# Column copies and column additions of a mixture-of-experts stage: unrolled groups of eight against inner device loops of eight

## The chip, the cores and the metric

The kernel runs on one core of a Trainium2 chip, in one launch. The metric is the device time of that core in microseconds. The median of three runs of the kernel before is 1713.27 us (1712.4 to 1713.66). One execution was taken with the hardware profiler; its own time was 1714.72 us, and the profile shows a span of 1713.0 us in it.

## The reference

One layer of a trunk over 512 tokens of width 1024: two attention-like branches, a cross attention, then a mixture of 32 experts with the four best per token, then a last normalisation. The stage that is changed is the mixture:

```python
logits = ht @ w_router + b_router
top_val, top_idx = lax.top_k(logits, 4)
gate = softmax(top_val)
...
hc  = xb @ w1[e] + b1[e]                 # rows of one expert: 1024 -> 2048
glu = minimum(hc[..., :D_FF], 7.0)
lin = clip(hc[..., D_FF:], -7.0, 7.0)
act = glu * sigmoid(1.702 * glu) * (lin + 1.0)
y   = act @ w2[e] + b2[e]                # 1024 -> 1024
...
out = segment_sum(y * gate, token)       # every token: the sum over its four experts
x = x + out
```

All is float32. One expert has 8 MB of `w1` and 4 MB of `w2`, so the 32 experts are 384 MB of weights, read once.

## The kernel before

The first 700 us or so are the dense part (projections, attention, router); it isn't touched. After it the tokens stand as columns: `h_cols` holds the normalised tokens (128 partitions x 8 rows of features per token column), `acc_t` the same layout for the sum that becomes the output.

**Experts.** They are taken in the order of how many tokens they have. The expert at an even place has room for 96 tokens (g = 3 groups of 32), the one at an odd place for 64 (g = 2). Two experts make a pair, `CYCLE = (3, 2)`. For expert n the work passes through the engines so:

- TensorE finds the token numbers (`index`), DVE writes them as integers to a row `tok_row` (L1433) and keeps a copy in `tok_acc` (L1445).
- The columns of these tokens are gathered out of `h_cols` into `x_t`: ACT copies the first half, 16g columns (L989), POOL the other half (L497).
- TensorE: `up` (L1990), 8 weight chunks of 1 MB; DVE `swiglu` first half (L1536); ACT the silu (L1004); DVE second half (L1540); TensorE turns the result (`act_turn`, L1955), ACT keeps it (L1009); TensorE `down` (L2016), 4 chunks of 1 MB; ACT scales (L1017); TensorE turns it (`y_turn`, L1936); ACT keeps the columns in `y_cols` (L997).
- The columns are added into `acc_t` at their token's place: DVE adds the first 32g-32 columns, POOL the last 32 (L509 on both). For the last but one expert in order (NE-2) DVE adds 48 and POOL 48.

**How a group of eight columns runs.** A TENSOR_LOAD brings eight token numbers into registers (L489). Then, for each column, one fused register instruction computes the address (the order lists it as ISA, the trace as FUSED_REGOPS), and one copy or addition follows. All groups of one expert stand in the program one after the other.

**Loops and order.** TensorE's program is unrolled over all experts. ACT, POOL and DVE have an outer device loop over pairs (L1061, L707, L1567) with the first and last experts outside of it. In the program those bodies are 197 (ACT), 340 (POOL) and 258 (DVE) instructions long. SP refills 18 weight slots of 1 MB in a loop (L531), each when TensorE has used it. Every engine works through its program in order; semaphores tie them: `x_act` and `x_pool` (columns copied, awaited by `up`), `acc_done` and `acc_pool` (columns added by DVE and POOL, awaited by the next additions, by ACT's L997, and at the end by TensorE's `tile_back(1)`, L1941).

On DVE one turn of the loop is: add the columns of expert p-2, then `swiglu` of expert p, then the row and the choice of later experts. On ACT: silu, scale, keep, keep the columns, then copy the columns for the expert after next. For expert 1 the copies come ahead of the silu of expert 0 in ACT's program; for expert NE-2 the additions come ahead of `swiglu` of the last expert in DVE's program.

Of the kernel before, what the change touches and what calls it, by code (L numbers as in the profile page):

```python
# [15 lines left out]
ALU = mybir.AluOpType  # L16
ACT = mybir.ActivationFunctionType
# [7 lines left out]
T = 512  # L25
# [8 lines left out]
NE = 32  # L34
# [6 lines left out]
GR = 3  # L41
# [43 lines left out]
def groups(p):  # L85

    return GR if p < 2 else CYCLE[p % 2]
# [80 lines left out]
def layer_kernel(nc, x, mem, w_in, w_sb_o, w_ret_o, w_mix_out, w_cq, w_ckv, w_co,  # L168
# [7 lines left out]
    with ExitStack() as ctx:  # L176
# [91 lines left out]
        acc_t = view(4096, KT, T)  # L268
# [8 lines left out]
        at = 12928  # L277
# [14 lines left out]
        at = 12 * CAP  # L292
# [27 lines left out]
        def m_(a, n):  # L320
            return moe[:, a:a + n]

        def x_t(g, b):
            return m_(1024 - 1024 * b, KT * 32 * g).rearrange("p (k n) -> p k n", k=KT)

        h_cols = w_(8192, KT * T).rearrange("p (k n) -> p k n", k=KT)
        tok_row, tok_acc = ([buf[0:1, at + CAP * b:at + CAP * b + CAP].bitcast(U32) for b in range(2)]
                            for buf, at in ((moe, 768), (spare, 960)))
        y_cols = spare[:, 0:GR * 256]
# [11 lines left out]
        def held(s):  # L341
# [57 lines left out]
        yt_made, yt_kept, acc_done, acc_pool, acc_step, acc_zero, row_kept = (  # L399
            sem(n) for n in ("yt_made", "yt_kept", "acc_done", "acc_pool", "acc_step", "acc_zero", "row_kept"))  # L400
        rows_saved, back_done, over_used = (sem(n) for n in ("rows_saved", "back_done", "over_used"))
        found_out, spread_done, now_ready = (sem(n) for n in ("found_out", "spread_done", "now_ready"))
        row_ready, x_act, x_pool = (sem(n) for n in ("row_ready", "x_act", "x_pool"))
# [83 lines left out]
        def load_tokens(engine, row, s):  # L487

            return nc.values_load_multi_w_load_instructions(  # L489
                row[:, s:s + 8], engines=[engine], min_val=0, max_val=T - 1,  # L490
                skip_runtime_bounds_check_because="the row is clamped to the last token when it is written")[1]

        def copy_tokens(engine, copy, b, g, lo, hi):

            for s in range(lo, hi, 8):
                for i, token in enumerate(load_tokens(engine, tok_row[b], s)):
                    ins = copy(x_t(g, b)[:, :, s + i:s + i + 1], h_cols[:, :, bass.ds(token, 1)])  # L497
            return ins

        def add_columns(engine, add, row, g, lo, hi, wait=None):  # L500

            columns = y_cols[:, 0:g * 256].rearrange("p (h j s n) -> p s h j n", h=2, j=g, s=4)
            for s in range(lo, hi, 8):
                for i, token in enumerate(load_tokens(engine, row, s)):
                    if wait is not None and s + i:
                        wait(s + i)
                    at = acc_t[:, :, bass.ds(token, 1)].rearrange("p (s h) n -> p s h n", h=2)
                    j, n = divmod(s + i, 32)
                    ins = add(at, at, columns[:, :, :, j, n:n + 1], ALU.add)  # L509
                    if wait is not None and s + i < hi - 1:  # L510
                        ins.then_inc(acc_step, 1)
            return ins
# [90 lines left out]
        def _(pool):  # L603
# [69 lines left out]

            bias_of(sel_now, 0)
            def copy_part(b, g):
                copy_tokens(mybir.EngineType.Pool, nc.gpsimd.tensor_copy, b, g, 16 * g, 32 * g).then_inc(x_pool, 1)

            def add_rows(n, g, b, first=None):
                pool.wait_ge(row_kept, n + 1)
                pool.wait_ge(yt_kept, n + 1)  # L680
                pool.wait_ge(acc_done, n)
                pool.wait_ge(acc_pool, n)
                pool.sem_inc(bias_turn, 1)
                add_columns(mybir.EngineType.Pool, nc.gpsimd.tensor_tensor, tok_acc[b], g,
                            32 * g - 32 if first is None else first, 32 * g).then_inc(acc_pool, 1)

            pool.wait_ge(row_ready, 2)
            copy_part(1, groups(1))
# [32 lines left out]
            n = pool.value_load(n_over, min_val=0, max_val=OVER)  # L721
            with pool.If(n > 0):

                with pool.Fori(0, OVER) as j:
                    with pool.If(j < n):
                        b = pool.value_load(table[0:1, bass.ds(j, 1)], min_val=0, max_val=OB - 1)
# [9 lines left out]
        def _(act):  # L736
# [85 lines left out]
            for step in range(len(UNITS) + 3):  # L822
                if step < len(UNITS):
                    p, kb = UNITS[step]
                    n = T - P * kb
# [4 lines left out]
                    b = 2 * (step % RING)  # L830
# [6 lines left out]
                if 2 <= step < len(UNITS) + 2:  # L837
# [5 lines left out]
                    b = 2 * (u % RING)  # L843
# [134 lines left out]
            for t in range(TT):  # L978
                ins = nc.scalar.activation(gate[:, t, :], top[:, t, 0:TOPK], ACT.Exp, bias=names["nmax"][:, t:t + 1],
                                           accum_out=names["gsum"][:, t:t + 1])  # L980
# [5 lines left out]
            act.preload_act_table_set("silu_and_others")  # L986

            def copy_part(b, g):
                copy_tokens(mybir.EngineType.Activation, lambda out, in_: nc.scalar.activation(out, in_, ACT.Copy), b, g, 0, 16 * g).then_inc(x_act, 1)  # L989

            def y_cols_keep(n, g, over=False):
                act.wait_ge(yt_made, n + 1)
                act.wait_ge(acc_done, n)
                if not over:
                    act.wait_ge(acc_pool, n)
                act.sem_inc(bias_turn, 1)
                nc.scalar.activation(y_cols[:, 0:g * 256].rearrange("p (h n) -> p h n", h=2), ps[:, 6:8, 0:g * P], ACT.Copy).then_inc(yt_kept, 1)  # L997

# [76 lines left out]
            n = act.value_load(n_over, min_val=0, max_val=OVER)  # L1075
# [22 lines left out]
        def _(dve):  # L1098
# [62 lines left out]
            for step in range(len(UNITS) + 3):  # L1161
                if step < len(UNITS):
                    p, kb = UNITS[step]
                    n = T - P * kb
                    b = 2 * (step % RING)
# [3 lines left out]
                if step < len(UNITS):  # L1169
# [7 lines left out]
                    for hh in range(2):  # L1177
                        high, low = soft_parts(hh, kb)
                        ins = nc.vector.tensor_tensor(low, z[:, hh, :], high, ALU.subtract)
# [260 lines left out]
            def keep_row(n, g, b, added=None):  # L1440

                dve.wait_ge(row_ready, n + 1)
                if added is not None:
                    dve.wait_ge(acc_pool, added)
                nc.vector.tensor_copy(tok_acc[b][:, 0:32 * g], tok_row[b][:, 0:32 * g]).then_inc(row_kept, 1)  # L1445

            def now(n, g, used=None):
# [7 lines left out]
            def add_rows(n, g, b, last=None):  # L1455

                dve.wait_ge(row_kept, n + 1)
                dve.wait_ge(yt_kept, n + 1)
                dve.wait_ge(acc_done, n)
                dve.wait_ge(acc_pool, n)  # L1460
                dve.sem_inc(bias_turn, 1)
                add_columns(mybir.EngineType.DVE, nc.vector.tensor_tensor, tok_acc[b], g, 0,
                            32 * g - 32 if last is None else last).then_inc(acc_done, 1)

            key, shift = names["key"], names["shift"]
            chain(nc.vector.scalar_tensor_tensor(key, names["cnt"], float(NE), iota[:, 0:NE], ALU.mult, ALU.subtract))
# [109 lines left out]
            last = expert_at(NE - 1)  # L1576
# [13 lines left out]
            n = dve.value_load(n_over, min_val=0, max_val=OVER)  # L1590
# [49 lines left out]
        def _(pe):  # L1640
# [152 lines left out]
            for h in range(1, HEADS + 1):  # L1793
                if h < HEADS:
                    retention_scores(h)
                if h >= 1:
                    g = h - 1
# [171 lines left out]
            def up(n, g, sel, first=False, over=None, between={}):  # L1969

                if not first:
                    pe.wait_ge(x_act, n)
                    pe.wait_ge(x_pool, n)
                    pe.wait_ge(s_ready, n)
                    pe.wait_ge(lin_ready, n)
                pe.wait_ge(sel_ready, sel)
                for j in range(g):
                    for s in range(4):
                        ins = nc.tensor.matmul(ps[32 * s:32 * s + 32, j, :], sel_now, b_in[:, s, :, :], start=True, stop=False,  # L1979
                                               tile_position=(0, 32 * s), skip_group_check=True)  # L1980
                if first:
                    ins.then_inc(sel_used, 1)
                xt = x_t(g, 0 if over is not None else n % 2)
                for k in range(KT):
                    if first:
                        pe.wait_ge(xt_kept, k + 1)
                    w = chunk_in(None if over is not None else up_chunk(n, k), over, k).rearrange("p (g s n) -> p s g n", g=2, s=4)
                    for j in range(g):
                        for s in range(4):
                            ins = nc.tensor.matmul(ps[32 * s:32 * s + 32, j, :], xt[:, k, 32 * j:32 * j + 32], w[:, s, :, :],  # L1990
                                                   start=False, stop=(k == KT - 1), tile_position=(0, 32 * s), skip_group_check=True)
                    ins.then_inc(w_used, 1)
                    if k in between:
                        between[k]()
# [67 lines left out]
            def tile_back(t):  # L2062
                if t == 0:
                    pe.wait_ge(s_ready, NE)
                    pe.wait_ge(lin_ready, NE)
                elif t == 1:
                    pe.wait_ge(acc_done, NE - 1)
                    pe.wait_ge(acc_pool, NE - 1)
                    pe.wait_ge(gl_kept, 1)
                    pe.wait_ge(now_ready, NE - 1)  # L2070
                else:
                    pe.wait_ge(y_kept, NE - 1)
                back_turn(t)
# [110 lines left out]
```

## Time and profile before

| | |
|---|---|
| median of three runs | 1713.27 us (1712.4 to 1713.66) |
| the profiled execution | 1714.72 us |
| span in it | 1713.0 us |
| TensorE busy | 1659.4 us, 97% |
| DVE busy | 650.7 us, 38% |
| ACT busy | 549.4 us, 32% |
| POOL busy | 442.1 us, 26% |
| weights and data moved | 473.48 MB |
| additions, L509: DVE, POOL | 1520 and 1008 columns, 190 and 220 ns each |
| copies: POOL L497, ACT L989 | 1248 and 1248 columns, 211 and 206 ns each |

The page is read with care: busy TensorE includes matmuls whose ends are modelled, and in the second half of the kernel the DMA engines are busy all the time as well. Register and branch instructions are not counted as busy; their times come from the rows of the engine's sequencer (ACTq, DVEq, POOLq).

### The profile page before, as it was taken

To read this page: it belongs to the slowest core of one execution; us is meant where nothing else is said; L and a number is where in the kernel's file an instruction comes from. 1 tells how busy PE (TensorE), PEld (TensorE's weight loads), DVE (VectorE), ACT (ScalarE), POOL (GpSimd) and SP (SyncE) were. 2 spreads that over 40 slices of the span, in tenths; PEclk is the share of its full clock that TensorE was granted. 3 is DMA by queue.
4 is the path that set the end of the run, shared out by engine and by line. 5 is a ranking of instruction groups with operands and counts; after the bars stand their busy time and mean duration, and the time that the engine had idled before them with its cause. 6 is when DMAs were issued, how large, how long until landed. Compare 5 with 4: busy or idle time off the path is not lost.

```text
span 1713.0 us, 47653 instructions
## 1 busy us (share of the span) xinstructions
PE 1659.4 (97%) x15942; PEld 953.2 (56%) x15942; DVE 650.7 (38%) x2471; ACT 549.4 (32%) x1890; POOL 442.1 (26%) x2395
## 2 busy tenths in 40 slices
PE   7989999999999999999999999999999999999997
PEld 6756887788889867634343444344443333433443
DVE  4344525533645351642423323332423232232233
ACT  5465232443325342332323132223223222231222
POOL 0011300000000001053344354334444443442422
PEclk9999999999999999999999999999999999999999
DMA  7201621224225505489999999999999999999992
GB/s 250 74 25 55 204 87 62 76 76 170 100 98 172 197 25 206 158 351 370 410 408 418 419 419 419 418 419 419 406 404 413 397 405 408 386 409 405 393 416 108
DMA packets 86630, 473.48 MB, mean 276 GB/s; under 512 B 7696, under 2 KB 7728, under 8 KB 36896
## 3 DMA queue, kind: packets, MB, share of 16 engines
q1 hardware_dynamic: 83920, 461.40, 67.9%
q0 software_dynamic: 2480, 9.15, 1.8%
q8 instruction: 128, 2.10, 0.5%
q14 instruction: 102, 0.84, 0.1%
HBM read 466.33 MB, written 2.10 MB: 273 GB/s over the span
## 4 chain that ended last, share of the span: by engine, by line
PE 72%; SPq 13%; DMA 10%; DVE 2%; issue 1%; ACT 1%; POOL 0%; DVEq 0%; ACTq 0%
PE ps L1990 19%; SPq L531 13%; PE ps L1643 10%; PE ps L1644 10%; PE ps L1645 10%; PE ps L2016 9%; DMA ring<-in_w_exp_in 7%; DMA moe<-in_w_exp_in 3%; PE ps L1739 1%; PE ps L1786 1%; PE ps L1806 1%; PE ps L483 1%; PE ps L1955 1%; PE ps L1979 1%; PE ps L1936 1%
## 5 line engine op out<-in xcount | busy, mean ns | idle before, releaser
L509 DVE TENSOR_TENSOR work<-work,spare 128x8 f32 x1520 | 210.9, 190 | 441.2 <-issue 431.3
L1990 PE MATMUL ps<-ring,moe 128*32 128x512 f32 x3056 | 341.2, 595 | 10.8 <-DMA ring<-in_w_exp_in 10.7
L2016 PE MATMUL ps<-ring,moe 128*32 128x256 f32 x4256 | 235.1, 379 | 0.0
L497 POOL COPY moe<-work 128x8 f32 x1248 | 190.4, 211 | 161.1 <-issue 118.2
L1990 PEld LDWEIGHTS ps<-ring,moe 128*32 128x32 f32 x3056 | 95.5, 110 | 237.2 <-issue 205.4
L509 POOL TENSOR_TENSOR work<-work,spare 128x8 f32 x1008 | 180.6, 220 | 177.1 <-ACT spare L997 142.9
L1104 DVE TENSOR_TENSOR wl<-raw,wh 128x1024 fp32r<-128x1024 f32 x102 | 123.6, 1224 | 231.6 <-ACT wh L748 231.6
L1990 PE MATMUL ps<-moe 128*32 128x512 f32 x1696 | 194.3, 594 | 5.5 <-DMA moe<-in_w_exp_in 5.5
L2016 PEld LDWEIGHTS ps<-ring,moe 128*32 128x32 f32 x4256 | 127.4, 110 | 98.1
L748 ACT ACTIVATE wh<-raw 128x1024 fp32r<-128x1024 f32 x102 | 106.9, 1060 | 224.0 <-PE ps L1645 224.0
L989 ACT ACTIVATE moe<-work 128x8 f32 x1248 | 153.3, 206 | 75.6 <-issue 62.0
L1643 PE MATMUL ps<-oph,wh 128*128 128x512 f32 x384 | 151.7, 395 | 4.6 <-DVE opl L1139 2.2
L1644 PE MATMUL ps<-opl,wh 128*128 128x512 f32 x384 | 150.7, 392 | 0.0
L1645 PE MATMUL ps<-oph,wl 128*128 128x512 f32 x384 | 150.4, 392 | 0.0
L1004 ACT ACTIVATE moe<-ps 128x768 f32<-128x768 f32 (+1 forms) x32 | 22.7, 711 | 298.9 <-DVE moe L1536 298.9
L1017 ACT ACTIVATE moe<-ps,spare 128x256 f32<-128x256 f32 x79 | 32.2, 472 | 266.2 <-PE ps L2016 266.2
L1990 PEld LDWEIGHTS ps<-moe 128*32 128x32 f32 x1696 | 51.3, 110 | 118.6 <-issue 103.2
L667 POOL CAST sel_c<-work 96x32 bf16 (+1 forms) x64 | 28.9, 482 | 288.8 <-PE ps L2007 288.8
L1643 PE MATMUL ps<-wh,oph 128*128 128x512 f32 x248 | 97.5, 393 | 0.7 <-ACT work L806 0.7
L1644 PE MATMUL ps<-wl,oph 128*128 128x512 f32 x248 | 96.6, 389 | 0.0
L1645 PE MATMUL ps<-wh,opl 128*128 128x512 f32 x248 | 96.5, 389 | 0.0
L1643 PEld LDWEIGHTS ps<-oph,wh 128*128 128x128 f32 x384 | 72.9, 190 | 21.9 <-issue 6.0
(307 smaller groups left out, 1861.0 us busy)
## 6 DMA issues: line engine op xcount, KB each, us to landing
ring<-in_w_exp_in SPq DMA_DIRECT2D x150, 1024.0 KB, 25.9
ring<-in_w_exp_out SPq DMA_DIRECT2D x106, 1024.0 KB, 27.5
moe<-in_w_exp_in SPq DMA_DIRECT2D x84, 1024.0 KB, 26.3
raw<-in_w_in SPq DMA_DIRECT2D x25, 1024.0 KB, 5.2
work<-in_w_exp_in SPq DMA_DIRECT2D x22, 1024.0 KB, 28.2
work<-in_w_exp_out SPq DMA_DIRECT2D x20, 1024.0 KB, 25.5
raw<-in_w_ckv SPq DMA_DIRECT2D x8, 1024.0 KB, 5.0
raw<-in_w_ret_o SPq DMA_DIRECT2D x4, 1024.0 KB, 5.1
```

The lines of the kernel that those rows point to most:

```text
L497: ins = copy(x_t(g, b)[:, :, s + i:s + i + 1], h_cols[:, :, bass.ds(token, 1)])
L509: ins = add(at, at, columns[:, :, :, j, n:n + 1], ALU.add)
L531: sp.dma_start(held(s), expert_chunk(e, c)).then_inc(w_ring[s], 16)
L748: nc.scalar.activation(half_hi(g), raw[:, c % RAW, g % 2 * PC:(g % 2 + 1) * PC], ACT.Copy).then_inc(w_hi, 1)
L989: copy_tokens(mybir.EngineType.Activation, lambda out, in_: nc.scalar.activation(out, in_, ACT.Copy), b, g, 0, 16 * g).then_inc(x_act, 1)
L1017: ins = nc.scalar.activation(y_sb[:, j, :], ps[:, 4 + j // 2, a:a + 256], ACT.Copy, scale=gate_now[:, j:j + 1])
L1104: nc.vector.tensor_tensor(half_lo(g), raw[:, g // 2 % RAW, g % 2 * PC:(g % 2 + 1) * PC], half_hi(g), ALU.subtract).then_inc(w_lo, 1)
L1643: nc.tensor.matmul(o, a_hi_, b_hi_, start=start, stop=False)
L1644: nc.tensor.matmul(o, a_hi_, b_lo_, start=False, stop=False)
L1645: return nc.tensor.matmul(o, a_lo_, b_hi_, start=False, stop=stop)
L1990: ins = nc.tensor.matmul(ps[32 * s:32 * s + 32, j, :], xt[:, k, 32 * j:32 * j + 32], w[:, s, :, :], start=False, stop=(k == KT - 1), tile_ ...
L2016: ins = nc.tensor.matmul(y_bank(s, j), at[:, a, j, q, :], w[:, a, s, :], start=False, stop=(q == W2 - 1 and a == 1), tile_position=(0, 32 ...
```

## The change

The eight columns of a group become the body of an inner device loop. The group's number is a register, so that both the place in the row of token numbers and the column in `x_t` or `y_cols` are computed when it runs. The semaphores of the copies and of POOL's additions are now incremented once per group, and the numbers that are awaited are scaled to that. DVE keeps the last eight columns of an expert unrolled, since `acc_done` is still incremented once per expert.

```diff
+        def load_some(engine, row, at):
+            return nc.values_load_multi_w_load_instructions(
+                row[:, bass.ds(at, 8)], engines=[engine], min_val=0, max_val=T - 1,
...
+        def pool_copies(n):
+            return sum(2 * groups(k) for k in range(1, n + 1))
...
             def copy_part(b, g):                                   # POOL
-                copy_tokens(mybir.EngineType.Pool, nc.gpsimd.tensor_copy, b, g, 16 * g, 32 * g).then_inc(x_pool, 1)
+                with pool.Fori(2 * g, 4 * g) as eight:
+                    for i, token in enumerate(load_some(mybir.EngineType.Pool, tok_row[b], eight * 8)):
+                        ins = nc.gpsimd.tensor_copy(x_t(g, b)[:, :, bass.ds(eight * 8 + i, 1)], h_cols[:, :, bass.ds(token, 1)])
+                    ins.then_inc(x_pool, 1)
...
-                add_columns(mybir.EngineType.Pool, nc.gpsimd.tensor_tensor, tok_acc[b], g,
-                            32 * g - 32 if first is None else first, 32 * g).then_inc(acc_pool, 1)
+                for j in range(first // 32, g):
+                    with pool.Fori(max(first - 32 * j, 0) // 8, 4) as eight:
+                        for i, token in enumerate(load_some(mybir.EngineType.Pool, tok_acc[b], eight * 8 + 32 * j)):
+                            at = acc_t[:, :, bass.ds(token, 1)].rearrange("p (s h) n -> p s h n", h=2)
+                            ins = nc.gpsimd.tensor_tensor(at, at, columns[:, :, :, j, bass.ds(eight * 8 + i, 1)], ALU.add)
+                        ins.then_inc(acc_pool, 1)
...
             def copy_part(b, g):                                   # ACT
-                copy_tokens(mybir.EngineType.Activation, lambda out, in_: nc.scalar.activation(out, in_, ACT.Copy), b, g, 0, 16 * g).then_inc(x_act, 1)
+                with act.Fori(0, 2 * g) as eight:
+                    for i, token in enumerate(load_some(mybir.EngineType.Activation, tok_row[b], eight * 8)):
+                        ins = nc.scalar.activation(x_t(g, b)[:, :, bass.ds(eight * 8 + i, 1)], h_cols[:, :, bass.ds(token, 1)], ACT.Copy)
+                    ins.then_inc(x_act, 1)
...
             def add_rows(n, g, b, last=None):                      # DVE
-                add_columns(mybir.EngineType.DVE, nc.vector.tensor_tensor, tok_acc[b], g, 0,
-                            32 * g - 32 if last is None else last).then_inc(acc_done, 1)
+                last = (32 * g - 32 if last is None else last) - 8
+                for j in range(last // 32 + 1):
+                    if last > 32 * j:
+                        with dve.Fori(0, min(last - 32 * j, 32) // 8) as eight:
+                            for i, token in enumerate(load_some(mybir.EngineType.DVE, tok_acc[b], eight * 8 + 32 * j)):
+                                at = acc_t[:, :, bass.ds(token, 1)].rearrange("p (s h) n -> p s h n", h=2)
+                                nc.vector.tensor_tensor(at, at, columns[:, :, :, j, bass.ds(eight * 8 + i, 1)], ALU.add)
+                add_columns(mybir.EngineType.DVE, nc.vector.tensor_tensor, tok_acc[b], g, last, last + 8).then_inc(acc_done, 1)
...
-                    pe.wait_ge(x_act, n)
-                    pe.wait_ge(x_pool, n)
+                    pe.wait_ge(x_act, pool_copies(n) if over is None else over * (2 * GR) + (pool_copies(NE - 1) + 2 * GR))
+                    pe.wait_ge(x_pool, pool_copies(n) if over is None else over * (2 * GR) + (pool_copies(NE - 1) + 2 * GR))
...
-                    pe.wait_ge(acc_pool, NE - 1)
+                    pe.wait_ge(acc_pool, 4 * (NE - 2) + 6)
```

In the built program an address that was folded from three register operations per column is folded from six in the loop, still in one fused instruction per column. Each loop has one fused instruction of its own at its head, and a register addition and a compare-and-branch at its end. The bodies of the outer loops shrink to some 90 (ACT), 164 (POOL) and 200 (DVE) instructions; an inner loop is 20 instructions long.

On ACT, the copies for expert 1 stand between the keeping of the columns of expert 0 (L1022 of the kernel before) and the silu of expert 0 (L1004). Before, the first group of six:

```order
L1022 ACTIVATE moe<-ps,small 128x96 x8
L489 TENSOR_LOAD moe
L989 ISA
L989 ACTIVATE moe<-work 128x8
...
L1004 ACTIVATE moe<-ps 128x768
```

The same place now, with the loop that runs six times (its lines are L1001 and L1003, the silu is L1019):

```order
L1037 ACTIVATE moe<-ps,small 128x96 x8
L1001 UNCONDITIONAL_BRANCH
L1001 ISA
L495 TENSOR_LOAD moe
L1003 ISA
L1003 ACTIVATE moe<-work 128x8
...
L1001 REGISTER_ALU
L1001 COMPARE_AND_BRANCH
L1019 ACTIVATE moe<-ps 128x768
```

Nothing has changed its place among the other work; each group gained the fused instruction at its head, the register addition and the branch.

On DVE, the additions of expert NE-2 stand between the copy of its row (L1445) and `swiglu` of the last expert (L1536). Before, six groups of eight in a row:

```order
L1445 COPY spare<-moe 1x96
L489 TENSOR_LOAD spare
L509 ISA
L509 TENSOR_TENSOR work<-work,spare 128x8
...
L1536 TENSOR_SCALAR moe<-ps 128x512
```

The same place now: a loop of four groups, a loop of one group, and the last group unrolled (loops L1481 and L1484, the unrolled group L512, the row's copy L1460, `swiglu` L1558):

```order
L1460 COPY spare<-moe 1x96
L1481 UNCONDITIONAL_BRANCH
L1481 ISA
L495 TENSOR_LOAD spare
L1484 ISA
L1484 TENSOR_TENSOR work<-work,spare 128x8
...
L1481 REGISTER_ALU
L1481 COMPARE_AND_BRANCH
L489 TENSOR_LOAD spare
L512 ISA
L512 TENSOR_TENSOR work<-work,spare 128x8
...
L1558 TENSOR_SCALAR moe<-ps 128x512
```

Here too the order of the work is kept; the first loop's jump, head and end stand a second time, for the loop of one group, ahead of the unrolled one.

## Rows read from the trace of the kernel before

**Rows 1.** The page: its first line, with the span.

```profile
span 1713.0 us, 47653 instructions
```

**Rows 2.** Busy time by stretch: PE, PEld, DVE, ACT, POOL, granted clock, DMA share, GB/s.

```profile
741.00:743.00 2.00, 2.00 (x16) 0.59 (x12) 1.90 (x11) 1.54 (x15) 1.52 (x11) 0.50 0.59 234
743.00:745.00 2.00, 2.00 (x16) 0.44 (x12) 1.93 (x4) 1.38 (x12) 2.00 (x7) 0.72 0.02 8
1000.00:1059.00 59.00, 59.00 (x788) 24.69 (x784) 19.16 (x114) 15.93 (x91) 25.29 (x148) 1.00 1.01 419
1321.30:1384.70 63.40, 59.98 (x784) 24.12 (x780) 19.09 (x116) 15.92 (x91) 25.35 (x150) 1.00 1.00 404
```

**Rows 3.** Timeline, first expert: start, us, engine, line, tiles, count [idle before].

```profile
734.72 0.97 ACT L989 ACTIVATE moe<-work 128x8 f32 x8 [0.46 <-issue]
737.49 0.81 ACT L1004 ACTIVATE moe<-ps 128x768 f32<-128x768 f32 x1 [1.80 <-DVE moe L1536]
739.42 0.88 PE L1955 MATMUL ps<-ident,moe 128*128 128x128 f32 x6 [2.04 <-DVE moe L1540]
741.05 17.15 PE L1990 MATMUL ps<-ring,moe 128*32 128x512 f32 x144
782.51 15.63 PE L1990 MATMUL ps<-ring,moe 128*32 128x512 f32 x144
```

**Rows 4.** Timeline of one pair in the middle, DVE and PE.

```profile
1033.02 1.08 DVE L509 TENSOR_TENSOR work<-work,spare 128x8 f32 x8 [0.59 <-issue]
1037.46 0.96 DVE L1536 TENSOR_SCALAR moe<-ps 128x768 f32<-128x768 f32 x1 [3.36 <-PE ps L1990]
1039.37 0.96 DVE L1540 SCALAR_TENSOR_TENSOR moe<-moe 128x768 f32<-128x768 f32 x1 [0.95 <-ACT moe L1004]
1045.86 0.87 PE L1955 MATMUL ps<-ident,moe 128*128 128x128 f32 x6
```

**Rows 5.** Timeline of the last expert, and the last weight chunk in the chain.

```profile
1676.72 6.01 POOL L509 TENSOR_TENSOR work<-work,spare 128x8 f32 x32 [0.32 <-issue]
1682.02 1.08 DVE L509 TENSOR_TENSOR work<-work,spare 128x8 f32 x8 [0.56 <-issue]
1684.66 2.05 PE L1941 MATMUL ps<-ident,work 128*128 128x128 f32 x16
1684.80 0.69 DVE L1536 TENSOR_SCALAR moe<-ps 128x512 f32<-128x512 f32 x1 [1.70 <-PE ps L1990]
...
1655.58 27.19 DMA ring<-in_w_exp_in
```

**Rows 6.** Sequencers by line: count, ns min/median/max, first and last start in us.

```profile
L1061 ACTq ALU_OP  x1: 35/35/35, 1025.3 to 1025.3; - x1
L1061 ACTq FUSED_REGOPS  x1: 50/50/50, 1025.6 to 1025.6; - x1
L1567 DVEq ALU_OP  x1: 40/40/40, 1006.4 to 1006.4; - x1
L1567 DVEq FUSED_REGOPS  x1: 63/63/63, 1006.8 to 1006.8; - x1
L707 POOLq COMPARE_BRANCH  x1: 45/45/45, 1026.8 to 1026.8; - x1
L707 POOLq FUSED_REGOPS  x1: 73/73/73, 1032.4 to 1032.4; - x1
L989 ACTq FUSED_REGOPS  x1248: 46/46/57, 727.2 to 1635.8; - x179
L509 DVEq FUSED_REGOPS  x96: 57/57/57, 1021.1 to 1057.1; - x96
L664 POOLq FUSED_REGOPS  x72: 46/152/183, 750.5 to 1638.3; - x72
L1385 DVEq FUSED_REGOPS  x55: 57/190/216, 726.8 to 1616.3; - x55
```

**Rows 7.** DMA by queue, 1000 to 1060 us: packets, MB, share of 16 engines.

```profile
q14 instruction: 5, 0.04, 0.2%
```

More of the change, by code:

```diff
@@ L491, in load_tokens @@
                 skip_runtime_bounds_check_because="the row is clamped to the last token when it is written")[1]
[L493 to L498, printed above, removed]
+        def load_some(engine, row, at):
+            return nc.values_load_multi_w_load_instructions(
+                row[:, bass.ds(at, 8)], engines=[engine], min_val=0, max_val=T - 1,
+                skip_runtime_bounds_check_because="the row is clamped to the last token when it is written")[1]
+        def pool_copies(n):
+            return sum(2 * groups(k) for k in range(1, n + 1))
         def add_columns(engine, add, row, g, lo, hi, wait=None):
@@ L681, in add_rows @@
                 pool.wait_ge(acc_done, n)
-                pool.wait_ge(acc_pool, n)
+                pool.wait_ge(acc_pool, n * 4)
                 pool.sem_inc(bias_turn, 1)
-                add_columns(mybir.EngineType.Pool, nc.gpsimd.tensor_tensor, tok_acc[b], g,
-                            32 * g - 32 if first is None else first, 32 * g).then_inc(acc_pool, 1)
+                columns = y_cols[:, 0:g * 256].rearrange("p (h j s n) -> p s h j n", h=2, j=g, s=4)
+                first = 32 * g - 32 if first is None else first
+                for j in range(first // 32, g):
[4 more added lines that the diff above has]
+                        ins.then_inc(acc_pool, 1)
             pool.wait_ge(row_ready, 2)
@@ L994, in y_cols_keep @@
                 if not over:
-                    act.wait_ge(acc_pool, n)
+                    act.wait_ge(acc_pool, n * 4)
                 act.sem_inc(bias_turn, 1)
@@ L1443, in keep_row @@
                 if added is not None:
-                    dve.wait_ge(acc_pool, added)
+                    dve.wait_ge(acc_pool, added * 4)
                 nc.vector.tensor_copy(tok_acc[b][:, 0:32 * g], tok_row[b][:, 0:32 * g]).then_inc(row_kept, 1)
@@ L1459, in add_rows @@
                 dve.wait_ge(acc_done, n)
-                dve.wait_ge(acc_pool, n)
+                dve.wait_ge(acc_pool, n * 4)
                 dve.sem_inc(bias_turn, 1)
-                add_columns(mybir.EngineType.DVE, nc.vector.tensor_tensor, tok_acc[b], g, 0,
-                            32 * g - 32 if last is None else last).then_inc(acc_done, 1)
+                columns = y_cols[:, 0:g * 256].rearrange("p (h j s n) -> p s h j n", h=2, j=g, s=4)
+                last = (32 * g - 32 if last is None else last) - 8
[6 more added lines that the diff above has]
+                add_columns(mybir.EngineType.DVE, nc.vector.tensor_tensor, tok_acc[b], g, last, last + 8).then_inc(acc_done, 1)
             key, shift = names["key"], names["shift"]
```

## The prediction

> **What bounds the kernel now.** I read the page first, for the span of 1713.0 us [rows 1]; the execution took 1714.72 us, so 1.7 us lie around the span. Then I cut the expert stage into windows. In the pair of experts from 1000 us TensorE is busy 59.00 of 59.00 us, and in the pair from 1321.3 us 59.98 of 63.40 us [rows 2]: here TensorE waits 3.4 us for weights. The DMA share is 1.00 or more in both. So the weight stream runs without a gap from the first experts to the end, and by the second window it has overtaken TensorE as the limit. In both windows the three engines that the change touches are far from full: DVE 19, ACT 16, POOL 25 us of 59 [rows 2]. What they do costs time only where TensorE, or a weight slot that TensorE has to free, waits for them.
>
> Therefore I looked in the timeline for such places, and found two.
>
> The first is ahead of the saturated stream. At 737.49 us ACT starts the silu of expert 0, and TensorE waits 2.04 us for DVE's second half of it before `act_turn` at 739.42 us [rows 3]. ACT's copies for expert 1 stand ahead of that silu and end at 735.69 us, 1.80 us early. The DMA share falls to 0.59 and 0.02 in the two windows behind it [rows 2]: slots are full, the stream waits for TensorE. A delay of TensorE here shifts the whole stream, and the end with it.
>
> The second is the tail. The last weight chunk is issued at 1655.58 and lands 27.19 us later; behind it stand the last matmuls and DVE's `swiglu` at 1684.80 us [rows 5]. DVE's additions for expert NE-2 end at 1683.10 us, 1.70 us ahead of it. TensorE's `tile_back(1)` at 1684.66 us also waits for these additions.
>
> Everywhere between there is more room. In the middle of the kernel DVE waits 3.36 us between its additions and `swiglu`, and `act_turn` starts 5.5 us after DVE's second half has ended (1045.86 against 1040.33) [rows 4].
>
> **The change part by part.** It removes no data operation and adds none. Per group it adds a loop's end and head, and per column a longer address.
>
> The loop's price I take from the outer loops that exist. ACT's back edge goes from the addition at 1025.3 us to the head's fused instruction at 1025.6 us, which takes 50 ns: 0.35 us and some 0.05 for the step to the next instruction, 0.40 us. DVE's goes from 1006.4 to 1006.8 us, and 63 ns: 0.46 us [rows 6]. To enter a loop and to leave it I allow 0.35 us together, an estimate from the same rows: about one back edge. The Trainium skill, in "Advanced Engine Details and Errata", section "Control Flow Timing", gives a compare-and-branch some 108 ns. The rows show 0.2 us and more from the branch to the next instruction; by the page's figure the sum below would come out about 1 us lower.
>
> The column's price is not shown: no row has an address folded from six operations. The fused instruction with three takes 46 ns on ACT and 57 ns on DVE; the loop heads, with five, take 50 ns on ACT, 63 ns on DVE and 73 ns on POOL [rows 6]. Other address instructions, those that pick an expert, take 152 ns on POOL and 190 ns on DVE in the middle [rows 6]. So a column gets dearer by 4 ns on ACT and 6 on DVE (low end) or by 106 and 133 ns (high end). I take the increment of POOL's loop head, 73 less 46, 27 ns, and 57/46 of it on DVE, 33 ns: simple arithmetic without a comparison, nearest to the loop heads.
>
> *First place.* ACT copies 48 columns in 6 groups: 5 back edges x 0.40 = 2.0, entry and exit 0.35, 48 x 0.027 = 1.3, together 3.6 us. Less the 1.80 us of room, the silu comes 1.8 us late, and with it `act_turn` and the stream. POOL's copies for the same expert are awaited only by `up(1)` behind `act_turn`; they end about when ACT's do and grow by as much, so they are not later than the silu chain that follows ACT's.
>
> *Tail.* DVE adds 48 columns: 40 in a loop of four groups and a loop of one, 8 unrolled. 3 back edges x 0.46 = 1.4, two entries and exits 0.7, 40 x 0.033 = 1.3, together 3.4 to 3.5 us. Less 1.70 us, `swiglu` comes 1.8 us late. `tile_back(1)` is late by the same, and then stands directly ahead of `act_turn`, which waits for `swiglu` anyway. POOL's additions end at 1682.73 us [rows 5] and have 6 groups too; with POOL's prices, those of ACT, they end at about 1686.4 us, not later than DVE's at 1686.6.
>
> *Middle.* DVE's longest turn adds 64 columns: 5 back edges, two entries and exits and 56 columns are 2.3 + 0.7 + 1.8 = 4.8 us. It eats the 3.36 us of rest and makes `swiglu` 1.5 us late, of the 5.5 us that `act_turn` leaves. The work that covers it is the `down` matmuls of the expert before. I cost it at nothing; were the cover gone, 1.5 us in each of some 13 pairs would be 20 us. ACT gains some 6 us per pair on 16, POOL some 11 on 25: both stay below 37 of 59.
>
> *Instruction fetch.* POOL's back edge takes 5.6 us, from 1026.8 to 1032.4 us, where DVE's and ACT's take 0.2 to 0.4 us [rows 6], and in this pair the instruction queue moves 5 packets, 0.04 MB [rows 7]. POOL's body is the longest of the three (340 instructions against 258 and 197), so I read this as code that was dropped and had to be fetched again. The Trainium skill, in "Runtime: NRT & Kernel Launch", section "Instruction fetch mechanics", has the rule: a taken branch to a target outside the two pages held forces a fetch. The trace agrees. With POOL's body at 164 instructions this goes. POOL's own 5.6 us are hidden, but the bytes are not where the stream sets the end: 13 pairs x 0.04 MB = 0.52 MB, at 404 to 419 GB/s [rows 2] 1.2 us won.
>
> *Sum.* 1.8 + 1.8 - 1.2 = +2.4 us on 1714.72, that is 1717.1 us for the profiled execution. It stood 1.45 us above the median, so against the median I say 1715.7 us. Low end of the column price: ACT 2.35 + 0.2 - 1.80 = 0.75, DVE 2.1 + 0.2 - 1.70 = 0.6, sum +0.2 us. High end: ACT 2.35 + 5.1 - 1.80 = 5.6, DVE 2.1 + 5.3 - 1.70 = 5.7, sum +10.1 us. Below nothing can come only from the fetches, since each group still issues all that it did.
>
> **The rivals.**
>
> *Dearer than taken (slower).* One mechanism at the same two places: the fused address of six operations costs more than the loop heads suggest. From 0.5 us more at each (column prices of 37 and 46 ns, or thereabouts) the sum passes 3.4 us; at the high end it is 1723.4 us. A longer idle of TensorE adds to it: behind the 2.04 us wait the granted clock was 0.50 and 0.72, the lower of the two levels, 1.2 GHz, for part of it, and the 144 matmuls took 17.15 us instead of 15.63 [rows 2, 3], 1.5 us. At the tail TensorE would now idle some 2 us where it hardly does. Against it: the loop heads are cheap, and the tail's clock may stay. Time 1717.5 to 1724 us, typically 1719.5.
>
> *Absorbed and repaid (faster).* The slack at both places is larger than one execution shows, or the delay at 739 us is made up by the stream, and the fetches cost the stream more than their bytes, since each comes in between the weights' packets. For it: between the windows of rows 2 the rate fell from 419 to 404 GB/s, which is 1.5% of the time there. Against it: the same 5 fetches stand in the window with 419. A quarter of that fall given back over some 380 us is 3.4 us (380 x 15/419 / 4) and the 1.2 us of bytes come on top: 1708.7 us.
>
> *A loop across a border of the code blocks (much slower).* If an inner loop of 20 instructions lay so that every back edge fetched as POOL's does now, each would cost 5.6 us; 5 of them in one expert's copies on ACT are 28 us, and over the middle no room would hide it: above 1750 us. Against it, in rows: DVE's body of 258 instructions comes back in 0.4 us, though it is longer than any loop added.
>
> *Nothing reaches the end.* If only the fetch relief counted, 1712.1 us.
>
> **How the numbers follow.** A difference within 0.2%, 3.4 us, can't be told from no change here. The forecast, with its column price between the low end and the point above, I give 0.47 (1713.5 to 1716.7), nothing reaching the end 0.06: together 0.53 for same. Dearer than taken has 0.35, the border 0.03: slower 0.38. Absorbed and repaid has 0.09: faster. The range leaves out the border, the upper part of the dearer case and most of the repaid one: 1711.3 to 1721.8 us.
>
> **What would show it.** Right: ACT's groups for expert 1 at a period of about 2.05 us instead of 1.43, the silu of expert 0 late and TensorE's wait ahead of `act_turn` near 4 us; DVE's last additions ending after the last matmul of `up`, and `swiglu` waiting for them; hardly any packets of the instruction queue of POOL in the middle. Wrong: fused instructions of 100 ns and more in the loops; gaps of TensorE in the pairs from 1000 us; an instruction fetch at the inner back edges; or TensorE's wait at the first place unchanged.

## The result and the profile after

The changed kernel takes 1694.28 us (median of four runs, 1692.88 to 1694.95) against 1713.47 us, a ratio of 0.9888 with a 95% interval of 0.9871 to 0.9905: 19.2 us faster, where 2.4 us slower was forecast with a range of 1711.3 to 1721.8 us. In a later comparison on one chip it was 1695.17 against 1713.23 us, 0.9897 (0.9880 to 0.9913).

Four lines of the page after; the first is to be held against [rows 1]. The second is the rate in 40 slices of the span, the third the packets of queue 14 (one of two that the page calls instruction queues), the fourth the chain of work that ended last:

```profile
span 1691.2 us, 49650 instructions
GB/s 253 75 25 58 204 87 63 62 92 147 127 93 156 223 26 163 174 333 354 403 414 419 420 419 420 420 419 419 419 420 419 420 420 419 420 419 419 419 396 124
q14 instruction: 27, 0.22, 0.0%
PE 94%; DVE 2%; ACT 2%; issue 1%; DMA 0%; DVEq 0%; ACTq 0%; SPq 0%; POOL 0%
```

The last three of them on the page before:

```profile
GB/s 250 74 25 55 204 87 62 76 76 170 100 98 172 197 25 206 158 351 370 410 408 418 419 419 419 418 419 419 406 404 413 397 405 408 386 409 405 393 416 108
q14 instruction: 102, 0.84, 0.1%
PE 72%; SPq 13%; DMA 10%; DVE 2%; issue 1%; ACT 1%; POOL 0%; DVEq 0%; ACTq 0%
```

From the 22nd slice on the rate now stays at 419 or 420 GB/s until the last two slices; before, it fell to between 386 and 416 from the 29th on. Queue 14 carries 27 packets in the whole kernel; before it had 102. The chain that ends last is TensorE for 94%, and DMA has 0% of it where it had 10%. The two windows of [rows 2], again as PE, PEld, DVE, ACT, POOL, clock, DMA share, GB/s:

```profile
1000.00:1059.00 59.00, 59.00 (x800) 24.77 (x790) 21.37 (x115) 17.81 (x93) 25.32 (x150) 1.00 1.01 419
1321.30:1384.70 63.40, 63.40 (x826) 25.97 (x820) 23.84 (x130) 17.72 (x91) 25.23 (x148) 1.00 1.01 420
```

In the second window TensorE is busy all the time (59.98 of 63.40 us before), and the rate is 420 instead of 404. So the gain lies in the wait of TensorE for weights: 3.4 us in this pair, nothing in the pair from 1000 us. On the page before, the matmuls of `up` with the idle time ahead of them and what ended most of it:

```profile
L1990 PE MATMUL ps<-ring,moe 128*32 128x512 f32 x3056 | 341.2, 595 | 10.8 <-DMA ring<-in_w_exp_in 10.7
L1990 PE MATMUL ps<-moe 128*32 128x512 f32 x1696 | 194.3, 594 | 5.5 <-DMA moe<-in_w_exp_in 5.5
```

These waits for weight chunks, 16.2 us in the whole kernel, are gone: the page after has 0.0 us in both places (its L2012). The three engines with the loops do not work less: DVE has 21.4 us instead of 19.2 in the first window.

Where the old wait came from stands at the end of the old weight stream, in windows that the prediction does not use. Kernel before, same columns:

```profile
1672.00:1674.00 2.00, 2.00 (x24) 0.58 (x20) 0.65 (x6) 0.50 (x1) 0.66 (x4) 1.00 0.71 291
1674.00:1676.00 2.00, 2.00 (x24) 0.65 (x20) 1.48 (x12) 0.00 (x0) 1.88 (x11) 1.00 0.15 61
1676.00:1678.00 2.00, 2.00 (x24) 0.58 (x20) 1.24 (x9) 0.00 (x0) 1.68 (x11) 1.00 0.07 29
1680.00:1682.00 2.00, 1.94 (x20) 0.42 (x16) 1.10 (x8) 0.00 (x0) 1.87 (x12) 1.00 0.07 29
...
1684.00:1686.00 2.00, 2.00 (x20) 1.34 (x13) 0.69 (x1) 0.48 (x1) 0.00 (x0) 1.00 0.75 254
...
1692.00:1694.00 2.00, 2.00 (x21) 1.54 (x24) 0.00 (x0) 0.00 (x0) 0.00 (x0) 1.00 0.07 29
1694.00:1696.00 2.00, 2.00 (x26) 0.54 (x20) 0.00 (x0) 0.00 (x0) 0.00 (x0) 1.00 0.00 0
```

The share falls from 1.00 to 0.07 at about 1674 us and stays near there to 1694 us, but for 1684 to 1686 us, where POOL's load of `g_final` (0.5 MB) comes in between. One of 16 DMA engines is 1/16 = 0.06. Fifteen engines had brought all their parts of the weights, and one worked on alone for some 20 us. The last matmuls of `up` waited 0.56 us for it at 1682.81 us, for the chunk of [rows 5]. (The prediction calls this chunk the last one; it is the last of `up`, and four of `down` were issued behind it.) In the kernel after the end looks otherwise: half of the engines (share 0.5) go on alone for 10 us and more, and TensorE is not waiting for them.

```profile
1646.00:1648.00 2.00, 2.00 (x18) 0.92 (x18) 0.00 (x0) 0.66 (x1) 0.00 (x0) 1.00 0.51 213
1654.00:1656.00 2.00, 2.00 (x24) 0.65 (x20) 1.26 (x8) 0.00 (x0) 1.32 (x9) 1.00 0.50 209
```

```profile
DMA packets 1, 0.01 MB, mean 26 GB/s; under 512 B 0, under 2 KB 0, under 8 KB 0
q14 instruction: 1, 0.01, 6.2%
```

So the engine that is left over carries instruction packets between its weights. That these are POOL's this window does not say; the runs below do.

### The profile page after: what moved, and what is told of

Its sections match the earlier page's. It is cut to its first block, busy times and chain, and to the rows that moved or that the text cites. A ratio compares the mean times of both kernels' runs of the same rounds, so it can differ in the third digit from the quotient of the medians.

```text
span 1691.2 us, 49650 instructions
## 1 busy us (share of the span) xinstructions
PE 1651.5 (98%) x15942; PEld 954.4 (56%) x15942; DVE 685.5 (41%) x2471; ACT 577.5 (34%) x1891; POOL 440.8 (26%) x2395
## 4 chain that ended last, share of the span: by engine, by line
PE 94%; DVE 2%; ACT 2%; issue 1%; DMA 0%; DVEq 0%; ACTq 0%; SPq 0%; POOL 0%
PE ps L2012 32%; PE ps L2038 16%; PE ps L1665 10%; PE ps L1667 10%; PE ps L1666 10%; PE ps L1977 1%; PE ps L1958 1%; PE ps L2001 1%; PE ps L1761 1%; PE ps L1808 1%; PE ps L1937 1%; PE ps L1828 1%; PE ps L483 1%; PE ps L2029 1%; PE ps L1750 1%
## 5 line engine op out<-in xcount | busy, mean ns | idle before, releaser
L1484 DVE TENSOR_TENSOR work<-work,spare x1272 | 211.8, 183 | 447.4 <-issue 447.0
L2012 PE MATMUL ps<-ring,moe 128*32 128x512 f32 x3056 | 336.6, 593 | 0.0
L681 POOL COPY moe<-work x1248 | 205.1, 207 | 263.7 <-issue 262.8
L696 POOL TENSOR_TENSOR work<-work,spare x1008 | 180.7, 220 | 183.5 <-issue 183.5
L1003 ACT ACTIVATE moe<-work x1248 | 181.6, 219 | 126.2 <-issue 125.9
L2012 PEld LDWEIGHTS ps<-ring,moe 128*32 128x32 f32 x3056 | 97.1, 110 | 219.9 <-issue 217.6
L2012 PE MATMUL ps<-moe 128*32 128x512 f32 x1696 | 193.6, 593 | 0.0
L760 ACT ACTIVATE wh<-raw 128x1024 fp32r<-128x1024 f32 x102 | 106.8, 1060 | 222.9 <-PE ps L1667 222.9
L2012 PEld LDWEIGHTS ps<-moe 128*32 128x32 f32 x1696 | 51.9, 110 | 111.2 <-issue 107.1
L1019 ACT ACTIVATE moe<-ps 128x768 f32<-128x768 f32 (+1 forms) x32 | 22.7, 711 | 224.6 <-DVE moe L1558 224.6
L1667 PEld LDWEIGHTS ps<-oph,wl 128*128 128x128 f32 x384 | 72.1, 188 | 15.3
```

The source lines that it names most:

```text
L681: ins = nc.gpsimd.tensor_copy(x_t(g, b)[:, :, bass.ds(eight * 8 + i, 1)], h_cols[:, :, bass.ds(token, 1)])
L696: ins = nc.gpsimd.tensor_tensor(at, at, columns[:, :, :, j, bass.ds(eight * 8 + i, 1)], ALU.add)
L760: nc.scalar.activation(half_hi(g), raw[:, c % RAW, g % 2 * PC:(g % 2 + 1) * PC], ACT.Copy).then_inc(w_hi, 1)
L1003: ins = nc.scalar.activation(x_t(g, b)[:, :, bass.ds(eight * 8 + i, 1)], h_cols[:, :, bass.ds(token, 1)], ACT.Copy)
L1484: nc.vector.tensor_tensor(at, at, columns[:, :, :, j, bass.ds(eight * 8 + i, 1)], ALU.add)
L1667: return nc.tensor.matmul(o, a_lo_, b_hi_, start=False, stop=stop)
```

## The experiments

The lengths given for the bodies after the change were too high: POOL's outer body has 124 instructions, not 164, ACT's 73 instead of some 90, and DVE's some 130 instead of 200. The padded body below is therefore 300 long, not 340.

**POOL's copies alone.** Only the copies in POOL's outer loop become an inner loop; its body is 214 long.

```diff
-                copy_tokens(mybir.EngineType.Pool, nc.gpsimd.tensor_copy, b, g, 16 * g, 32 * g).then_inc(x_pool, 1)
+                if looped:                                   # in the outer loop alone
+                    with pool.Fori(2 * g, 4 * g) as eight:
+                        for i, token in enumerate(load_some(mybir.EngineType.Pool, tok_row[b], eight * 8)):
...
```

> The kernel before, with one thing of the change alone: POOL's copies inside its outer loop stand in an inner loop (outer body 214 instructions instead of 340); ACT, DVE and POOL's additions stay unrolled. Theory 1 (fetches load one DMA engine of 16: 5 packets x 309 ns x 13 pairs = 20 us on that engine, and a weight chunk lands only when all engines have brought their part): the 5 packets per pair are gone and so are the 20 us, and the first and last expert stay as before, so 1688 to 1691 us. Theory 2 (POOL's 5.6 us halt at its back edge makes its work late, the bytes don't matter): the same, 1688 to 1691. Theory 3 (the other rhythm of ACT's and DVE's columns leaves the weight stream alone): about 1713.

Measured: 1690.31 us, 0.9869 (0.9853 to 0.9886). Its windows:

```profile
1000.00:1059.00 59.00, 59.00 (x788) 24.74 (x784) 18.77 (x114) 16.00 (x93) 26.26 (x149) 1.00 1.01 420
1321.30:1384.70 63.40, 63.40 (x828) 26.14 (x824) 21.87 (x137) 15.92 (x91) 27.14 (x155) 1.00 1.01 419
```

TensorE is as full as in the changed kernel. Nothing on ACT and DVE was needed for the gain.

**ACT and DVE alone.** The counterpart: POOL's copies and, in the same way, its additions unrolled again (342 instructions), ACT and DVE looped.

```diff
-                with pool.Fori(2 * g, 4 * g) as eight:
-                    for i, token in enumerate(load_some(mybir.EngineType.Pool, tok_row[b], eight * 8)):
+                for eight in range(2 * g, 4 * g):
+                    for i, token in enumerate(load_tokens(mybir.EngineType.Pool, tok_row[b], eight * 8)):
...
```

> The changed kernel with POOL's copies and additions unrolled again (outer body 342 instructions); ACT and DVE keep their inner loops. Theories 1 and 2: 5 packets of instructions per pair and the 5.6 us halt are back, and the two ends are as late as in the changed kernel, so 1714 to 1718 us. Theory 3: about 1694.

Measured: 1716.72 us, 1.0019 (1.0008 to 1.0031). From 1000 to 1060 us the queue has its five packets again:

```profile
q14 instruction: 5, 0.04, 0.2%
```

Theory 3 is out. The loops by themselves cost 3 us or so (1.4 to 5.3 by the interval). That is near the forecast's 3.6 us for its two places, but it is not made up as forecast; the last runs below show that.

**Padding that is run.** 176 semaphore increments at the end of POOL's body, unrolled or in a loop.

```diff
+                for _ in range(176):
+                    pool.sem_inc(bias_turn, 1)
```

> The changed kernel with 176 semaphore increments (nobody waits for them) at the end of POOL's outer body, 164 + 176 = 340 instructions. Theory 1 and theory 2: about 5 packets per pair again, 1708 to 1717 us. Theory 3: about 1694, since ACT and DVE are untouched.

> The changed kernel with the same 176 semaphore increments run in an inner loop of 22 times 8, so that POOL spends their time in every pair but its body grows by 11 instructions alone. Theory 1: no packets, about 1694 us. Theory 2 (POOL being late by 6 us and more per pair is what costs): 1708 to 1717.

Measured: 1780.82 and 1767.64 us, both far above what any theory said. The timeline of POOL in the unrolled version shows why:

```profile
1039.74 1.40 POOL L696 TENSOR_TENSOR work<-work,spare  x8 [0.68 <-issue]
1063.81 0.35 POOL L670 CAST sel_c<-work 96x32 bf16 x2 [22.67 <-issue]
```

POOL is held up by 22.67 us in the pair, and with its 40 us of other work it becomes the bound. Of what the fetches cost the weight stream the two runs say nothing. They do show that a body of 300 fetches: from 1000 to 1060 us the unrolled one has 4 packets of queue 14, the one in a loop has none. The next four runs test the theories without so much of POOL's time.

**A body that is long but not run.** 400 instructions behind a branch that always goes past them.

```diff
+                with pool.If(m * 3 % 9 == 1):               # never true
+                    for _ in range(400):
+                        pool.sem_inc(bias_turn, 1)
```

> The changed kernel with 400 instructions behind a branch that is always taken past them, at the end of POOL's outer body (124 instructions without them): the body reaches over 500 places again, but runs nothing more than the branch. Theory 1 (the fetches fall on one DMA engine of 16): 4 to 8 packets of instructions per pair; 309 ns each on one engine, 13 pairs, that is 16 to 32 us of one engine, of which some 5 us are slack by now: 1702 to 1720 us, and at the end of the weight stream one engine works alone (DMA share 0.06). Theory 2 (POOL's halt makes its work late): the same time, but no lone engine at the end. Theory 3 (ACT's and DVE's rhythm): 1694.

Measured: 1715.38 us, 1.0011 (1.0000 to 1.0021): 21 us slower than the changed kernel (1694.28 us, and the next run has 1694.41 in the same comparison as this one). The queue has five packets per pair, and near the end one engine is alone (windows):

```profile
1676.00:1678.00 2.00, 2.00 (x20) 0.42 (x16) 1.33 (x8) 0.00 (x0) 1.31 (x8) 1.00 0.06 25
1678.00:1680.00 2.00, 1.44 (x20) 0.42 (x16) 1.33 (x8) 0.00 (x0) 1.31 (x9) 1.00 0.07 29
```

**A hold-up without fetches.** 40 increments in an inner loop.

```diff
+                with pool.Fori(0, 5):
+                    for _ in range(8):
+                        pool.sem_inc(bias_turn, 1)
```

> The changed kernel with 40 semaphore increments run in an inner loop of 5 times 8 at the end of POOL's outer body: POOL is held up by 5 to 7 us per pair, as by its halt in the kernel before, without fetching. Theory 1: 1694 us within 2. Theory 2: 1705 to 1717.

Measured: 1694.41 us, 0.9891 (0.9871 to 0.9910), the time of the changed kernel. The inner loop's rows of the sequencer from 1000 to 1062 us (count, ns, first and last start):

```profile
L724 POOLq ALU_OP  x5: 32/32/32, 1028.2 to 1031.6; - x5
L724 POOLq COMPARE_BRANCH  x5: 40/45/45, 1028.3 to 1031.7; - x5
L724 POOLq MOVE  x1: 29/29/29, 1027.5 to 1027.5; - x1
```

POOL is held up from 1027.5 to beyond 1031.7 us, some 4.3 us per pair, against 5.6 us at its old back edge [rows 6]. It costs nothing, so a hold-up of POOL of about this size is not the cause. The next run, in which POOL's body stays short, takes theory 2 out altogether.

**The same on ACT, and on both.** 450 instructions skipped on ACT; then 450 on ACT and 400 on POOL.

```diff
+                with act.If(m * 3 % 9 == 1):                # never true
+                    for _ in range(450):
+                        act.sem_inc(bias_turn, 1)
```

> The changed kernel with 450 instructions that are always branched past at the end of ACT's outer body (about 75 without them); POOL's body stays short. Theory 1: ACT's fetches cost as POOL's do, 1700 to 1720 us, with one engine alone at the end. Theory 2: 1694 to 1698, POOL being in time and ACT having 16 us of work in 59.

> Both of these: 400 instructions skipped on POOL, 450 on ACT, twice the packets. Theory 1, if both engines' fetches go through the same DMA engine: the losses of the two add up, some 1715 to 1740 us. Theory 1, if each has a DMA engine of its own: no slower than the slower of the two by more than 3 us. A theory by bytes alone (0.5 MB more at 419 GB/s): 1.3 us per engine, 1697 us.

Measured: ACT alone 1718.84 us, 1.0031 (1.0020 to 1.0041); both 1718.01 us, 1.0025 (1.0015 to 1.0034). In the run with both the queue carries twice as many packets from 1000 to 1060 us:

```profile
q14 instruction: 10, 0.08, 0.4%
```

and yet it is not slower than ACT's alone. Its windows at the end, and behind them one of ACT's alone:

```profile
1682.00:1684.00 2.00, 2.00 (x24) 0.51 (x16) 1.02 (x7) 0.00 (x0) 1.33 (x9) 1.00 0.13 53
1684.00:1686.00 2.00, 2.00 (x20) 0.49 (x16) 1.33 (x8) 0.00 (x0) 1.31 (x8) 1.00 0.12 49
1686.00:1688.00 2.00, 1.51 (x20) 0.42 (x16) 1.33 (x8) 0.00 (x0) 1.31 (x9) 1.00 0.13 53
```

```profile
1680.00:1682.00 2.00, 2.00 (x24) 0.46 (x16) 1.35 (x8) 0.00 (x0) 1.40 (x8) 1.00 0.07 29
```

0.13 is 2/16: with both, two engines are left over at the end; with one, a single engine. ACT's and POOL's fetches load a DMA engine each, and not the same one. With ACT's body long and POOL's short the loss is there as well, so it is not POOL's halt. Theory 1 holds in this form, and the theory by bytes (1697 us) is out.

**The two places of the forecast.** In the changed kernel, ACT's copies for expert 1 unrolled again; then, in another kernel, DVE's and POOL's additions of expert NE-2. Both stood in one comparison with the changed kernel and with POOL's copies alone.

```diff
-            copy_part(1, groups(1))                          # ACT, expert 1
+            for s in range(2 * groups(1)):
+                for i, token in enumerate(load_tokens(mybir.EngineType.Activation, tok_row[1], 8 * s)):
...
-            add_rows(NE - 2, CYCLE[0], 0, CAP // 2)          # DVE; POOL in the same way
...
+            add_columns(mybir.EngineType.DVE, nc.vector.tensor_tensor, tok_acc[0], CYCLE[0], 0, CAP // 2).then_inc(acc_done, 1)
```

> The changed kernel itself, for the comparison with the next three on one chip: 1694 us.

> The changed kernel with ACT's copies for expert 1 unrolled again. The forecast's term for the first place was 1.8 us; the trace after shows TensorE waiting 2.98 us ahead of act_turn(0) instead of 2.04, so 0.9 us of it came, and I expect 1693.3 us (0.5 to 2 us less than the changed kernel). A rival: the weight stream makes this up, no difference.

> The changed kernel with the additions of expert NE-2 unrolled again on DVE and POOL. From the start of the last 32 matmuls of up to the end of the span the changed kernel takes 3.6 us more than the kernel before takes from its last up matmul; forecast were 1.8 us, and 1.5 for the clock in the rival. I expect 1690.7 us (3 to 4 us less than the changed kernel); by the forecast's term alone 1692.5.

> The kernel before with POOL's copies alone looped: both places as in the kernel before and no fetches, so 1689 to 1690 us, 4 to 5 us less than the changed kernel.

Measured: 1695.17 us for the changed kernel (1694.36 to 1696.79); 1696.46 (1695.11 to 1697.31) with the first copies unrolled; 1691.02 (1690.23 to 1691.12) with the last additions unrolled; 1689.05 (1688.42 to 1692.51) for POOL's copies alone, 0.9866 (0.9848 to 0.9883) of the kernel before. The first place gives nothing that can be measured: the 0.9 us that its wait came to is within the spread of the runs. The last one gives 4.1 us. POOL's copies alone is the fastest of all, 6.1 us below the changed kernel.

## Why the prediction was wrong

**The step that failed** is the instruction fetch: "the bytes are not where the stream sets the end: 13 pairs x 0.04 MB = 0.52 MB, at 404 to 419 GB/s [rows 2] 1.2 us won". The packets were there and went away as forecast; the cause of the fetch, a body too long, was right too. The size of this one term turned the sign of the sum. I divided their bytes by the rate of 16 DMA engines, and they fall on one. At a sixteenth of 419 GB/s, 26 GB/s, 0.52 MB take 20 us, and POOL's copies alone won 22 to 24. By the same packets: 5 x 309 ns x 13 = 20 us. The Trainium skill, in "Runtime: NRT & Kernel Launch", section "Instruction fetch mechanics", says that an engine's sequencer drives a DMA queue of its own. The trace agrees in part: it lists POOL's and ACT's packets under one number, 14, but two DMA engines were left over at the end when both fetched, and one with either. The window with a share of 0.07 is the row that would have told. The 27.19 us of the last `up` chunk [rows 5] would not: the chunk in its place in the kernel after took 27.1 us.

The rival that had the direction right was "absorbed and repaid", with a chance of 0.09; its 1708.7 us are still 14 us above the result. It named the fall from 419 to 404 GB/s, and took a quarter of it, since "the same 5 fetches stand in the window with 419". That argument was the mistake: the lag of one engine adds up over pairs and is covered by the slots as long as they hold enough chunks. It shows in the rate only when they do not. In the pair from 1000 us the lag was already there and nobody waited for it. It shows in the time from issue to landing of the `up` chunks: from 850 to 910 us their median is 13.4 us before and 13.0 after, from 1000 to 1060 us 20.5 and 16.9, and from 1150 to 1210 us, before and after (the last number)

```profile
ring<-in_w_exp_in SPq DMA_DIRECT2D x12, 1024.0 KB, 28.4
ring<-in_w_exp_in SPq DMA_DIRECT2D x12, 1024.0 KB, 20.0
```

The difference grows from 0.4 over 3.6 to 8.4 us in about five pairs, which agrees with 1.5 us per pair. The rate between 1400 and 1500 us, in 40 slices, kernel before:

```profile
GB/s 360 380 354 390 397 436 413 419 370 344 354 406 423 429 423 423 423 400 419 419 416 423 410 410 419 279 351 383 390 393 367 357 416 429 311 374 423 410 429 413
```

It is 419 and more for a while and then dips below 360 (in the kernel after it never falls below 406 there): I read the dips as engines that had nothing to bring until the slow one freed a slot. That reading is argued from the rows, and no run tests it by itself.

**The column price was right.** I took 46 + 27 = 73 ns for ACT's fused instruction and 57 + 33 = 90 ns for DVE's. The rows after, from 1000 to 1060 us:

```profile
L1003 ACTq FUSED_REGOPS  x80: 70/74/79, 1017.4 to 1058.8; - x80
```

```profile
L1484 DVEq FUSED_REGOPS  x80: 88/93/113, 1018.6 to 1054.4; - x80
```

**The first place** came half as large. Rows after, as [rows 3]:

```profile
733.59 1.16 ACT L1003 ACTIVATE moe<-work  x8 [0.80 <-issue]
734.70 0.81 ACT L1019 ACTIVATE moe<-ps 128x768 f32<-128x768 f32 x1
...
736.63 1.54 PE L1977 MATMUL ps<-ident,moe 128*128 128x128 f32 x6 [2.98 <-DVE moe L1562]
739.35 15.95 PE L2012 MATMUL ps<-ring,moe 128*32 128x512 f32 x144
```

A group has a period of 1.16 + 0.80 = 1.96 us where I had 2.05, and TensorE waits 2.98 us where I had near 4. Unrolling these copies again brought no time back.

**The tail** was the other way: larger. Rows after, as [rows 5], and the clock in the window behind:

```profile
1655.73 3.62 PE L2012 MATMUL ps<-ring,moe 128*32 128x512 f32 x32
...
1660.58 1.14 DVE L512 TENSOR_TENSOR work<-work,spare 128x8 f32 x8 [0.74 <-issue]
1661.78 3.58 PE L1963 MATMUL ps<-ident,work 128*128 128x128 f32 x16 [2.43 <-DVE work L512]
1665.20 0.60 PE L1977 MATMUL ps<-ident,moe 128*128 128x128 f32 x4
```

```profile
1662.00:1664.00 2.00, 2.00 (x10) 2.00 (x11) 1.01 (x2) 0.60 (x1) 0.32 (x1) 0.50 0.44 121
```

TensorE waits 2.43 us for DVE's additions. Behind that wait it works at a granted clock of 0.50, the 1.2 GHz level, and `tile_back(1)` takes 3.58 us instead of 2.05 [rows 5]. With the additions unrolled the same place is

```profile
1657.33 3.62 PE L2023 MATMUL ps<-ring,moe 128*32 128x512 f32 x32
1660.88 2.05 PE L1974 MATMUL ps<-ident,work 128*128 128x128 f32 x16
...
1663.19 0.66 PE L1988 MATMUL ps<-ident,moe 128*128 128x128 f32 x4 [0.26 <-DVE moe L1568]
```

From the end of the last `up` matmul to `act_turn` it is 1663.19 - 1660.95 = 2.24 us, against 1665.20 - 1659.35 = 5.85 us in the changed kernel: 3.6 us, near the forecast's 1.8 and the 1.5 that I had put into the slower rival, together 3.3. What the runs gained, 4.1 us, is near it.

**The middle** was free, as forecast: TensorE has no gap in either window.

Net: the fetches' end won about 24 us (1713.23 to 1689.05 with POOL's copies alone; 22 in the earlier comparison, 1712.1 to 1690.31), and the loops that were not needed gave back 6 us of it, 4 of them at the tail.

What stays open: which of the 16 DMA engines it is, why half of them finish later than the others in the kernel after, and what the gain of POOL's copies alone has beyond the 20 us of the packets, 2 to 4 us. The other instruction queue, number 8, may not be read in the same way. From 1000 to 1060 us, before as after, it has

```profile
q8 instruction: 6, 0.10, 0.7%
```

which is 6.7 us of engine time. On one engine that would be four times the lag of queue 14, and the kernel after has no engine alone at its end. Spread over eight engines it would be an estimated 13 x 6.7 / 8 = 11 us on each, near the time that half of the engines work on alone there; no run tests that.

## What to carry to other kernels

Where a stream over all DMA engines sets the end, price the fetches of a loop such as POOL's or ACT's on the one engine that carries them, at a sixteenth of the rate here, and let the lag add up over the loop. Look at the DMA share in the last windows of the stream: 0.06 to 0.07 for several microseconds meant in these runs that one engine was behind. Shorten only the loop body that is fetched again, and leave work unrolled where another engine waits for its last column.

## What the runs showed of the hardware

- A loop whose body was 340 or 342 instructions on POOL, 124 with 400 skipped ones on POOL, or 73 with 450 skipped ones on ACT fetched 5 packets at every turn, and one of 300 on POOL fetched as well; bodies of 258 (DVE), 214 and 124 (POOL) did not. Instructions that are always skipped count like those that are run: 1715.38 us with them, 1694.41 without.
- ACT's and POOL's fetches come over different DMA engines: at the end one engine is left with either (share 0.07), two (share 0.13) with both.
- One engine of 16 that also carried 5 such packets of 309 ns per pair held up a stream of 419 GB/s: the kernel before takes 22 to 24 us more than the one with POOL's copies alone looped, which has none of them from 1000 to 1060 us.
